# The last down projection: from plain k tiles to seven products on pairs of them

**Profile.** The page is one execution under the profiler, slowest core; times in us unless marked ns, Lnnn a source line. Parts: engine busy times, 40 slices in busy tenths (PEclk is TensorE's granted clock), DMA queues, the critical chain, the costliest instruction groups (busy, mean ns, idle before and its releaser), DMA issues.

```text
span 3028.7 us, 47692 instructions
## 1 busy us (share of the span) xinstructions
PE 2909.7 (96%) x20002; PEld 2338.6 (77%) x20002; DVE 1822.3 (60%) x2306; ACT 1191.0 (39%) x1769; POOL 538.9 (18%) x228
## 2 busy tenths in 40 slices
PE   8999988889899999999899999999899999999999
PEld 6877777777688888888688767666688888878887
DVE  3156778741799889444885455555456655554445
ACT  4155545632645555321543343444334333221112
POOL 3310122221100000444141200000021000043342
PEclk9999999999999999999999999999899999999999
DMA  6433430002422222322444634444544333342322
GB/s 210 152 114 112 126 114 25 27 32 78 159 70 84 84 84 77 133 111 84 132 149 147 208 105 126 147 135 136 195 132 132 105 112 111 125 160 84 112 84 111
DMA packets 252247, 350.09 MB, mean 116 GB/s; under 512 B 11377, under 2 KB 187642, under 8 KB 252034
## 3 DMA queue, kind: packets, MB, share of 16 engines
q1 hardware_dynamic: 237058, 299.85, 31.0%
q10 hardware_dynamic: 14976, 47.19, 4.1%
HBM read 238.17 MB, written 108.82 MB: 115 GB/s over the span
## 4 chain that ended last, share of the span: by engine, by line
PE 87%; DVE 5%; issue 3%; DMA 2%; ACT 2%; SPq 1%; POOL 0%; DVEq 0%; ACTq 0%
PE ps L480 36%; PE ps L3159 17%; PE ps L2929 10%; PE ps L2095 5%; PE ps L664 4%; PE ps L1512 4%; PE ps L2146 2%; PE ps L2165 2%; PE ps L2123 1%; PE ps L1575 1%; PE ps L2126 1%; DMA kl<-qk_lo 1%; PE ps L1553 0%; PE ps L506 0%; PE ps L2131 0%
## 5 line engine op out<-in xcount | busy, mean ns | idle before, releaser
L446 POOL TENSOR_TENSOR wl<-wraw,wh 128x1024 fp32r<-128x1024 f32 x62 | 157.2, 2537 | 1118.0 <-ACT wh L441 1108.4
L2734 DVE SCALAR_TENSOR_TENSOR y<-ps,token_s,y 128x1024 f32<-128x1024 f32 x120 | 154.0, 1284 | 164.1 <-PE ps L480 164.0
L480 PE MATMUL ps<-xh,wh 128*128 128x512 f32 x752 | 237.9, 398 | 5.4 <-DVE yb L1318 1.4
L480 PE MATMUL ps<-xl,wh 128*128 128x512 f32 x752 | 233.7, 392 | 0.0
L480 PE MATMUL ps<-xh,wl 128*128 128x512 f32 x752 | 233.2, 391 | 0.0
L441 ACT ACTIVATE wh<-wraw 128x1024 fp32r<-128x1024 f32 x78 | 82.4, 1058 | 268.1 <-PE ps L480 206.4
L480 PEld LDWEIGHTS ps<-xh,wh 128*128 128x128 f32 x752 | 139.8, 190 | 47.2 <-issue 9.4
L2996 DVE TENSOR_TENSOR y<-ps,y 128x1024 f32<-128x1024 f32 x79 | 96.8, 1225 | 125.6 <-PE ps L480 125.6
L2795 POOL TENSOR_TENSOR d2l<-d2raw,d2h 128x2048 fp32r<-128x2048 f32 x16 | 74.0, 4624 | 520.8 <-ACT d2h L2786 520.8
L480 PEld LDWEIGHTS ps<-xl,wh 128*128 128x128 f32 x752 | 142.4, 189 | 30.3
L480 PEld LDWEIGHTS ps<-xh,wl 128*128 128x128 f32 x752 | 142.3, 189 | 30.2
(11 more groups left out here) (487 smaller groups left out, 7477.3 us busy)
## 6 DMA issues: line engine op xcount, KB each, us to landing
wraw<-in_w_in SPq DMA_DIRECT2D x48, 512.0 KB, 4.9
r_raw<-in_w_up SPq DMA_DIRECT2D x38, 512.0 KB, 3.8
residual<-src ACTq DMA_DIRECT2D x32, 512.0 KB, 5.0
w_raw<-in_w_up SPq DMA_DIRECT2D x32, 512.0 KB, 5.1
act_d<-act SPq DMA_DIRECT2D x32, 512.0 KB, 6.2
d2raw<-in_w_down SPq DMA_DIRECT2D x16, 1024.0 KB, 5.0
f2raw<-act_d SPq DMA_DIRECT2D x16, 1024.0 KB, 7.1
proj<-stage SPq DMA_DIRECT2D x30, 512.0 KB, 3.1
```

Source lines behind the costliest of these rows:

```text
L446: nc.gpsimd.tensor_tensor(wl[:, s, :, :], wraw[:, s, :, :], wh[:, s, :, :].bitcast(F32), ALU.subtract).then_inc(w_lo, 1)
L480: mm = nc.tensor.matmul(ps[:, bank + h, :], w, x[:, h * HALF:(h + 1) * HALF], start=start and k == 0, stop=stop and k == 2)
L2734: ins = nc.vector.scalar_tensor_tensor(out=y[:, m, :], in0=bank2(2 + m % 2), scalar=token_s2[:, m:m + 1], in1=y[:, m, :], op0=ALU.mult, op ...
```

**Timings so far.**

| What | us |
|---|---|
| median of three runs | 3028.0 |
| profiled execution, span from the first to the last instruction | 3028.7 |
| TensorE matmuls busy / VectorE / ScalarE / GpSimd | 2909.7 / 1822.3 / 1191.0 / 538.9 |
| first chunk of the down projection begins | 2663.0 |
| its last matmul ends | 3021.3 |

**Computes.**

```python
h2 = rms_norm_2(x, norm2[l])
x = x + jnp.square(jax.nn.relu(h2 @ w_up[l])) @ w_down[l]   # w_down: 4096 x 1024
return rms_norm_2(x, final_norm)
```

**Patch.** The first pair of k tiles stays as it was, but its row tiles are copied to `y` by ScalarE without the factor. The other 15 pairs are done in four chunks of 3, 4, 4 and 4 pairs. In a pair, the activations are a 2 x 2 block matrix A (index 1: token half, index 2: k tile; A11 is 128 features x 512 tokens), the weights B (index 1: k tile, index 2: column half). Seven products give the four 512 x 512 quarters of the output:

- P1 = A11 B11, P2 = A12 B21, P3 = S4 B22, P4 = A22 T4, P5 = S1 T1, P6 = S2 T2, P7 = S3 T3, with S1 = A21 + A22, S2 = S1 - A11, S3 = A22 - S2, S4 = A12 - S2, T1 = B12 - B11, T2 = B22 - T1, T3 = T2 - B11, T4 = B21 - T2, written over blocks that are no longer wanted. The eight sums S1 to S4, T1 to T4 are VectorE passes over two SBUF tiles.
- A product of a chunk runs as two half products ("steps") of up to two pairs: 4 row tiles x 2 pairs x 3 passes = 24 matmuls. There are 56 steps. For each, ScalarE rounds B and A (`down_round`, three steps ahead, three slots), VectorE makes the low part of A, and of B in even steps; GpSimd makes the low part of B in odd steps.
- GpSimd's pass waits (`down_shadow`) for VectorE's low part and sums in front of it and for the PSUM half that VectorE adds next.
- A product that ends is added by VectorE from its four PSUM banks in two instructions (`down_evac`): P2 to P5 to quarters of `y`, P1, P6, P7 to three sums kept in SBUF (in the first chunk ScalarE copies these). In the last chunk six more additions bring the kept sums to `y` (`down_gather`).
- Between P7 and P4 of each chunk TensorE transposes a quarter of the residual; VectorE adds it multiplied by the inverse factor `token_ms`, since the factor itself is now applied in the final normalisation (as a scale of ScalarE's squares and one more small product on VectorE per row tile).
- SP loads blocks of 128 x 4 pairs x 512 (1 MB) as their places come free. Semaphores of earlier stages are shared to make room for the new ones; their counts are shifted.

The core of the diff:

```diff
+DOWN_ORDER = ["P1", "P5", "P6", "P3", "P7", "P2", "P4"]
+TURN_ORDER = ["P1", "P5", "P6", "P3", "P7", "turn", "P4", "P2"]
+DOWN_BLOCKS = {"P1": ("A11", "B11"), "P5": ("A21", "B12"), "P6": ("A11", "B12"), "P3": ("A21", "B22"),
+               "P7": ("A11", "B11"), "P2": ("A12", "B21"), "P4": ("A22", "B12")}
+DOWN_SUMS = {"P5": ["T1", "S1"], "P6": ["T2", "S2"], "P3": ["S4"], "P7": ["T3", "S3"], "P4": ["T4"]}
+DOWN2_CHUNKS = [(1, 3), (4, 4), (8, 4), (12, 4)]
...
+        def token_copy(act, m):
...
+            act.wait_ge(down_done, TOKEN0 + m + 1)
+            nc.scalar.activation(y[:, m, :], bank2(2 + m % 2), ACT.Copy).then_inc(down_added, 1)
...
+        def down_loads(sp, g, c):
+            down_free(sp, g, c - 2, "P4", "A")
+            down_load(sp, g, c, "A22")
...
+            down_free(sp, g, c - 1, "P7", "A")
+            down_load(sp, g, c, "A11")
...
+        def down_round(act, g, s):
+            if s >= 3:
+                g.wait(act, "done", 2 * (s - 3) + 2)
+            for side in "BA":
+                down_ready(act, g, s, side)
+                raw, hi, lo = down_parts(g, s, side)
+                nc.scalar.activation(hi, raw, ACT.Copy).then_inc(g.sems["hi"], 1)
...
+        def down_shadow(pool, g, s):
+            g.wait(pool, "low_a", s + 1)
+            if s + 1 < len(g.steps):
+                c, product, h = g.steps[s + 1]
+                if product in DOWN_SUMS:
+                    g.wait(pool, "sum", g.sum_at[c, DOWN_SUMS[product][-1], h])
+            g.wait(pool, "done", 2 * (s - 2) + 1)
...
+        def down_low_pool(pool, g):
+            for s in range(1, len(g.steps), 2):
+                raw, hi, lo = down_parts(g, s, "B")
+                g.wait(pool, "hi", 2 * s + 1)
+                if s >= 3:
+                    down_shadow(pool, g, s)
+                nc.gpsimd.tensor_tensor(lo, raw, hi.bitcast(F32), ALU.subtract).then_inc(g.sems["low_b_pool"], 1)
...
+        def down_sum(dve, g, c, h, name):
...
+            nc.vector.tensor_tensor(to, left, right, op).then_inc(g.sems["sum"], 1)
...
+        def down_evac(eng, g, s):
...
+            for part in range(2):
+                g.wait(eng, "done", 2 * s + 1 + part)
...
+                if c == 0 and product in DOWN_SUMMED:
+                    nc.scalar.activation(to, of, ACT.Copy).then_inc(g.sems["copied"], 1)
...
+                    nc.vector.tensor_tensor(to, of, to, ALU.add).then_inc(g.sems["added"], 1)
...
+        def down_gather(dve, g, product):
...
+                nc.vector.tensor_tensor(to, to, g.sums[k][:, 2 * part:2 * part + 2, :], ALU.add).then_inc(g.sems["gathered"], 1)
...
+        def down_step_dve(dve, g, s):
+            if s and g.final(s - 1):
+                c, product, h = g.steps[s - 1]
+                if c or product not in DOWN_SUMMED:
+                    down_evac(dve, g, s - 1)
+                if product == "P7" and "turn" in g.order:
+                    add_residual(dve, g, c)
+            if s + 2 < len(g.steps):
+                if s % 2 == 0:
+                    down_low_b(dve, g, s + 2)
+                down_low_a(dve, g, s + 2)
+            if s + 3 < len(g.steps):
+                down_sums(dve, g, s + 3)
...
+        def down_step_act(act, g, s):
+            c, product, h = g.steps[s]
+            if s + 3 < len(g.steps):
+                down_round(act, g, s + 3)
+            if c == 0 and product in DOWN_SUMMED and g.final(s):
+                down_evac(act, g, s)
...
-            for c in range(DOWN2):
-                token_products(pe, c)
...
+            token_products(pe)
...
+            pe.wait_ge(down_added, TOKEN0 + TT)
+            down_steps_pe(pe, down2)
...
+            for s in range(len(down2.steps)):
+                down_step_dve(dve, down2, s)
+                if down2.steps[s] == (last, "P3", 1):
+                    down_gather(dve, down2, "P1")
+                elif down2.steps[s] == (last, "P7", 1):
+                    down_gather(dve, down2, "P6")
+                elif down2.steps[s] == (last, "P4", 1):
+                    down_gather(dve, down2, "P7")
+                elif down2.steps[s] == (last, "P2", 0):
+                    for t in (4, 5):
+                        token_norm(dve, t)
+            for t, normed in ((0, (6,)), (1, (7, 0)), (2, (1,)), (3, (2, 3))):
+                last_token_add(dve, down2, t)
+                for n in normed:
+                    token_norm(dve, n)
```

More of the change, by code:

```diff
@@ L79 @@
 DOWN1 = FF_TILES // 2
-DOWN2 = FF2_TILES // 2
 PAIRS2 = FF2_TILES // 2
@@ new lines, in split_token_lo, with down_load, down_free @@
+        def split_token_lo(pool):
+            d2_act.wait(pool, "dh", DOWN1)
+            d2_pool.done(nc.gpsimd.tensor_tensor(d2l[0][:, :, :], d2raw[0][:, :, :],
+                                                 d2h[0][:, :, :].bitcast(F32), ALU.subtract), "dl")
+        def down_load(sp, g, c, block):
+            first, pairs = g.chunks[c]
+            sp.dma_start(g.place(c, block)[:, 0:pairs, :], g.source(block, first, pairs)).then_inc(g.landed[block][0], 16)
+        def down_free(sp, g, c, product, side):
+            if c >= 0:
+                s = g.step_at[c, product, g.parts(c) - 1]
+                g.wait(sp, "hi", 2 * s + (2 if side == "A" else 1))
+                if side == "A":
+                    g.wait(sp, "low_a", s + 1)
+                else:
+                    for h in range(g.parts(c)):
+                        g.low_b_wait(sp, g.step_at[c, product, h])
@@ new lines, in down_ready, with down_parts @@
+        def down_ready(eng, g, s, side):
+            c, product, h = g.steps[s]
+            if (product, side) in DOWN_SUM_OF:
+                g.wait(eng, "sum", g.sum_at[c, DOWN_SUM_OF[product, side], h])
+            else:
+                g.block_wait(eng, c, DOWN_BLOCKS[product]["AB".index(side)])
+        def down_parts(g, s, side):
+            c, product, h = g.steps[s]
+            pairs = g.pairs(c, h)
+            count = pairs.stop - pairs.start
+            slot = g.slot(s)
+            raw = g.place(c, DOWN_BLOCKS[product]["AB".index(side)])
+            return raw[:, pairs, :], slot["h" + side][:, 0:count, :], slot["l" + side][:, 0:count, :]
@@ new lines, in down_sums, with down_target @@
+        def down_sums(dve, g, s):
+            c, product, h = g.steps[s]
+            for name in DOWN_SUMS.get(product, ()):
+                down_sum(dve, g, c, h, name)
+        def down_target(g, product, part):
+            tiles = slice(2 * part, 2 * part + 2)
+            if product in DOWN_SUMMED:
+                return g.sums[DOWN_SUMMED.index(product)][:, tiles, :]
+            row, half = {"P2": (0, 0), "P3": (0, 1), "P4": (1, 0), "P5": (1, 1)}[product]
+            return y[:, 4 * row + 2 * part:4 * row + 2 * part + 2, half * HALF:(half + 1) * HALF]
@@ new lines, in down_block @@
+        def down_block(pe, g, s, t, bank, opens):
+            c, product, h = g.steps[s]
+            pairs = g.pairs(c, h)
+            slot = g.slot(s)
+            rows = slice(t * P, (t + 1) * P)
+            for k in range(pairs.stop - pairs.start):
+                for n, (w, x) in enumerate((("hA", "hB"), ("hA", "lB"), ("lA", "hB"))):
+                    mm = nc.tensor.matmul(ps[:, bank + t, :], slot[w][:, k, rows], slot[x][:, k, :],
+                                          start=opens and k == 0 and n == 0, stop=k == pairs.stop - pairs.start - 1 and n == 2,
+                                          skip_group_check=True)
+            return mm
```

525 lines of the change are left out of this document (367 added, 158 removed).

**Effect.** Run time went down by 0.74%.

| Kernel | median, us | lowest to highest | ratio to before, 95% |
|---|---|---|---|
| before | 3028.23 | 3022.96 to 3028.81 (4 runs) | |
| changed | 3005.72 | 2999.31 to 3007.99 (4 runs) | 0.9926, 0.9911 to 0.9940 |
| changed, measured again | 3002.28 | 2996.28 to 3007.05 (5 runs) | 0.9919, 0.9905 to 0.9933 |

The change makes the kernel 0.7 to 0.8% faster. The forecast was 2997 (2985 to 3012): right in sign, inside the range, 8.7 us too fast. Of the 31 us that it promised, 22.5 came in the first measurement and 24.4 in the second (beside a median of 3026.65 for the kernel before).

A forecast was written before the change was run, and what follows sets the result against it. The prediction took TensorE, busy for 96% of 3028.7 us, to bound the kernel. 3028.7 - 40.8 + 8.6 + 1.0 = 2997.5 for the profiled execution, so 2997 us; own range 2986 to 3008, eight in ten 2985 to 3012.

The forecast's parts named there:

- TensorE, -40.8: Changed stage: 180 fewer matmuls at 0.2267 us each save 40.8 us; gains and waits around the transposes cancel.
- VectorE in a full chunk, at nothing: Four-pair chunks: VectorE needs 70.3 us against TensorE's 78.4, so it costs nothing for the first three chunks.
- rival 1: VectorE's slide at P5, P6, P7 outruns its lead; TensorE waits some 4 us per chunk: 3012 us, chance 0.12.
- GpSimd beside the PSUM additions, at nothing in chunks two and three: Seven 2.40 us passes per chunk lie beside VectorE's PSUM additions and cost 0, bounded by 2.4 us a pass.
- rival 2: GpSimd and VectorE meet over SBUF in every product, 2.4 us of VectorE a pass: about 3050 us, chance 0.07.
- The end, +8.6: Last chunk and norms: VectorE sets the end, 94.4 us from the chunk's start against 85.8 undisturbed, costing 8.6 us.
- gather P1 until 46.9: Last chunk: VectorE's two additions of P1's kept sum, 1.2 us each, end 46.9 us after TensorE's chunk start.
- all three gathers meet a GpSimd pass: Last chunk, upper end of the range: each gather meets a pass at 2.4 us, clock 4 us more: 3008.
- The second wait, ahead of P2: Last chunk: TensorE waits another 2.8 us for GpSimd's last pass, slowed by gather P7, before P2.
- The clock, +1.0 (bounds 0 and 5): Last chunk: TensorE's lowered clock after the two new waits adds 1 us, bounds 0 and 5.
- Rival 3: Last chunk: the end is not paid, gathers find idle time and norms follow TensorE: 2988 us, chance 0.05.
- Rival 4: Seven products: 1 MB blocks arrive late each chunk, 8 us of wait in four chunks: 3029 us, chance 0.04.

The follow-up runs named there:

- the extra product: On top of the moved gathers, the first halves of P1 and P5 run twice in every chunk, 192 matmuls more: 3033.40 us, ratio 1.0022.
- the run without its cover: Changed kernel, but GpSimd's passes wait for ScalarE's rounding alone, not for VectorE's passes and the PSUM half: 3018.93 us, ratio 0.9978.
- GpSimd behind the gathers: Changed kernel, but in the last chunk GpSimd's second-half passes of P7, P4 and P2 also wait for the gather beside them: 2992.98 us, ratio 0.9892.
- the moved gathers: Changed kernel, with P1's gather put behind the first half of P7, P6's and P7's behind the first half of P4: 2990.88 us, ratio 0.9880.

**Why the prediction was right, and by how much it was off.**

**TensorE, -40.8: right.** The matmuls taken out number 180, the price of one is shown by the extra product, and the period of a chunk was forecast at 78.4 us. The first transposes of the second and of the third chunk begin 77.96 us apart:

```profile
2802.59 0.60 PE L3082 MATMUL ps<-ident,rt_a 128*128 128x128 f32 x4
...
2880.55 0.60 PE L3082 MATMUL ps<-ident,rt_a 128*128 128x128 f32 x4
```

**VectorE in a full chunk, at nothing: right, with more room than I saw.** Its passes were counted at 63.8 us; the third chunk shows 63.75. No wait stands between the second chunk's P5 and the last chunk's turn, so rival 1, the slide at P5 to P7, didn't happen. But "8 us to spare" was too little: with seven more passes a chunk it still kept up. I had added the waits for ScalarE's roundings (6.5 us) to VectorE's work; they are idle time, which another pass can fill. By my own count, all low parts on VectorE would have taken 70.3 + 8.4 = 78.7 us for TensorE's 78.4; the run shows 70.07 of 79.00.

**GpSimd beside the PSUM additions, at nothing in chunks two and three: right but for two waits in chunk two, 0.8 us in sum.** One half product in the last chunk, VectorE's side of it (low part A, two sums, two PSUM additions, low part B):

```profile
2912.62 1.23 DVE L2899 TENSOR_TENSOR n_s_lA<-n_A,n_s_hA 128x1024 fp32r<-128x1024 f32 x1 [1.13 <-ACT n_s_hA L2893]
2913.76 1.22 DVE L2979 TENSOR_TENSOR n_B12x<-n_B,n_B12x 128x1024 f32<-128x1024 f32 x1
2914.90 1.22 DVE L2979 TENSOR_TENSOR n_A<-n_A,n_A 128x1024 f32<-128x1024 f32 x1
2916.04 2.35 DVE L3009 TENSOR_TENSOR n_u<-ps,n_u 128x1024 f32<-128x1024 f32 x2
2918.30 1.55 DVE L2905 TENSOR_TENSOR n_s_lB<-n_B12x,n_s_hB 128x1024 fp32r<-128x1024 f32 x1
```

and GpSimd's pass there, then two of those that met a gather, against the earlier trace rows:

```profile
2916.35 2.42 POOL L2923 TENSOR_TENSOR n_s_lB<-n_B12x,n_s_hB 128x1024 fp32r<-128x1024 f32 x1 [9.34 <-ACT n_s_hB L2893]
...
2948.21 3.17 POOL L2923 TENSOR_TENSOR n_s_lB<-n_B,n_s_hB 128x1024 fp32r<-128x1024 f32 x1 [8.20 <-DVE n_B12x L2979]
2961.62 3.20 POOL L2923 TENSOR_TENSOR n_s_lB<-n_B12x,n_s_hB 128x1024 fp32r<-128x1024 f32 x1 [10.24 <-DVE n_s_lA L2899]
```

The pass begins 0.31 us behind the first PSUM addition and takes 2.42 for 2.40; the additions take 2.35 for two. All that it costs is its overhang: the low part of B behind it takes 1.55 for 1.21. Without the waits for VectorE's order, in the run without its cover, the old trouble of the earlier trace rows is back in every second step, the ones that have a pass, which is rival 2. The half of its mechanism that delays VectorE is right; the other, that the pass itself is held, shows in two passes only (2.93 and 2.95 us, the others 2.35 to 2.41). It costs 18 us, not the 53 between my 3050 and 2997: a pass cost VectorE about 1.1 us (0.53 per low part of A, a pass in every second step), not 2.4, and VectorE's idle time took a part of that. (By its own terms rival 2 would decide above (87.1 - 70.3)/7 = 2.4 us a pass, not 2.2.)

**The end, +8.6: mis-sized; here the prediction was off.** The term that failed is "gather P1 until 46.9", "gather P6 58.6", "gather P7 71.1", each at 2 x 1.2 us. I let GpSimd's pass come "beside that addition", behind the gather. The code doesn't say so: the pass waits for the low part, the sum and the finished PSUM half, and none of these for the gather, which in VectorE's order stands between the sum and the PSUM addition. So the pass began with the gather, 0.31 us behind it (2948.21 and 2947.90), and both read and write SBUF only. The two additions of the first gather one by one (ns of the shortest, median and longest):

```profile
L3021 DVE TENSOR_TENSOR y<-y,n_u x2: 1218/2325/3432, 2947.9 to 2949.0; 128x1024 f32<-128x1024 f32 x2
```

That gives the order: the first addition at its plain 1.22 us, until 2949.1; then the pass, its 2.4, done at 2951.38, that is 3.17 behind its start; then the second addition, its 1.2, done at 2952.47 after 3.43. The Trainium skill's page "SBUF — State Buffer" says in "SBUF: two separate sides" that whoever starts first keeps the shared ports for its whole instruction. The trace agrees in both directions (3.17 us for the pass behind the first addition, 3.43 for the second addition behind the pass), and here the ports changed hands between two queued additions. This case stood in my range's upper end, as "all three gathers meet a GpSimd pass"; it should have been the forecast, and the diff alone would have told.

Counted from TensorE's start of the last chunk (2904.07; I had 2902.1):

| Step in the last chunk, us | predicted | after |
|---|---|---|
| gather P1 ends | 46.9 | 48.4 |
| gather P6 ends | 58.6 | 61.8 |
| P4 begins | 59.8 | 63.1 |
| P4 ends | 70.7 | 77.1 |
| gather P7 ends | 71.1 | 79.4 |
| first norm | 75.1 | 83.5 |
| last gain pass ends | 91.3 | 98.8 |
| end | 94.4 | 101.9 |

The second wait, ahead of P2, came out shorter than forecast (1.5 us for 2.8), since the pass didn't come behind the gather but beside it. The first two gathers make P4 3.3 us late, the clock in P4 another 3.1, the third gather 2 more (it begins when P4's first half has made room for the last low part, so it carries P4's lateness whole); the norms give 0.9 back (15.3 us for 16.2). That is 7.5 us at the end, and with the 2.0 by which the chunk began late 9.5; the 1.0 that I had put in for the clock leaves 8.5 between the forecast's 2997.5 for the span and 3006.0.

**The chunk's late begin: not in the sum.** Waits in the first two chunks make up 2.2 us, 1.4 for ScalarE's copies and 0.8 for GpSimd; a chunk that is 0.4 us shorter than forecast gives some back. The start wait of 1.3 us was foreseen, at 1.05.

**The clock, +1.0 (bounds 0 and 5): too low.** It costs 3.1 us in P4 (14.0 for 10.9) in one profile and 1.7 in the other, both within the bounds. In part it hangs on the same step: the wait was 6.8 us, not the 3.2 that I had put there. But with GpSimd behind the gathers, where the wait was 2.6, P4 still lost 1.8.

**Rivals 3 and 4.** Rival 3, an end that isn't paid (2988), is what the moved gathers come near to (2990.88; in the stage 323.6 for 319.0), so most of the end was a matter of order, open to the kernel, and not of the work. (The lower end of my range, 2986, should by the same sum have been 2987.) Rival 4, late loads, didn't show: no wait of TensorE ends with a transfer.

What is not settled: the clock's loss by itself. Each kernel without the collision also has a shorter wait, and the length of the wait alone doesn't tell: 2.64 us ahead of P4 cost clock and 2.92 ahead of P2, in the same execution, cost none.

**What to carry to other kernels.**

An order of waits that keeps two engines apart holds only for the neighbours it was made for: list, for every place where the pass can start, which instruction of the other engine starts with it, and look above all at the one chunk that has an extra pass in the row. Count an engine's waits for its feeder as room for more work, not as work. And where an engine sets the pace until the end, put what must be done once (sums to be gathered) where the others are idle, not in front of what it waits for.

**What the runs showed of the hardware.**

A VectorE pair of additions and a GpSimd pass, all in SBUF and begun 0.3 us apart, took 4.57 (1.22 and 3.43) and 3.17 us for 2.35 and 2.40; begun beside additions that read PSUM, 2.35 and 2.42. TensorE's granted clock fell to 0.50 behind a wait of 6.8 us and was back at 1.00 within 8 us of the wait's end; behind 2.64 us it stood at 0.66 for one stretch of 5 us (GpSimd behind the gathers, 2955 to 2960), and behind 2.20 us, with the low parts all on VectorE, it stayed at 1.00. These three waits stand behind the turn's 16 transposes; behind one of 2.92 us ahead of P2, which follows matmuls, it stayed at 1.00 (2970 to 2975). The square root's table load of 1.28 us was worth 0.9 in the stage when it was hidden (one profile each).
